# One 512-column matmul over operand and rest in up, up_2 and down, with half blocks of four output tiles

**Trace summary.** How to read it: one execution, slowest core, us unless ns; L and a number is a source line. 1 busy time by engine, 2 the same in 40 slices (tenths; PEclk the granted TensorE clock), 3 DMA queues, 4 the chain that set the end, 5 groups by cost and what they waited for, 6 DMA issues and landing times.

```text
span 2828.2 us, 47189 instructions
## 1 busy us (share of the span) xinstructions
PE 2718.1 (96%) x17766; PEld 2493.1 (88%) x17766; DVE 1782.5 (63%) x2302; ACT 1284.9 (45%) x1620; POOL 252.0 (9%) x181
## 2 busy tenths in 40 slices
PE   7999969999999999999999999899899999999997
PEld 7989969998999888888899999889878888889996
DVE  6555785654544567667674547997567767675444
ACT  4344554434433455554543434544445455444332
POOL 3000001230001100000000304510210000000010
PEclk9999989999999999999999999999999999999998
DMA  6554423555534555555555554445345565555553
GB/s 218 192 179 160 154 68 135 193 179 193 186 128 147 182 185 188 180 190 180 191 176 186 183 184 163 149 157 177 129 164 194 178 193 178 192 183 182 180 185 105
DMA packets 131690, 485.44 MB, mean 172 GB/s; under 512 B 14766, under 2 KB 14774, under 8 KB 131153
## 3 DMA queue, kind: packets, MB, share of 16 engines
q1 hardware_dynamic: 129744, 474.01, 51.2%
q0 software_dynamic: 1792, 9.18, 0.9%
HBM read 481.02 MB, written 2.11 MB: 171 GB/s over the span
## 4 chain that ended last, share of the span: by engine, by line
PE 88%; DVE 7%; ACT 2%; issue 1%; POOL 1%; DMA 0%; ACTq 0%; SPq 0%; DVEq 0%; POOLq 0%
PE ps L1539 87%; DVE w_lo L932 2%; PE ps L1847 1%; DVE acc L1352 1%; ACT w_hi L564 1%; DVE hbuf L1508 1%; DVE op_lo L979 1%; DMA raw<-in_weights 0%; DVE x_res L1511 0%; POOL sqb L499 0%; POOL sumsq L488 0%; POOL sumsq_w L488 0%; DVE proj L950 0%; POOL sqb L486 0%; DVE r_c L1113 0%
## 5 line engine op out<-in xcount | busy, mean ns | idle before, releaser
L932 DVE TENSOR_TENSOR w_lo<-raw,w_hi 128x1024 fp32r<-128x1024 f32 x900 | 1130.3, 1263 | 948.9 <-ACT w_hi L564 947.8
L564 ACT ACTIVATE w_hi<-raw 128x1024 fp32r<-128x1024 f32 x900 | 950.6, 1059 | 1253.3 <-PE ps L1539 1232.3
L1539 PE MATMUL ps<-op_hi,w_hi 128*128 128x256 f32 x2208 | 636.4, 288 | 38.2 <-DVE op_lo L979 19.2
L1539 PE MATMUL ps<-w_hi,op_hi 128*128 128x512 f32 x1664 | 655.2, 394 | 16.1 <-DVE op_lo L979 8.9
L1539 PE MATMUL ps<-w_lo,op_hi 128*128 128x512 f32 x1664 | 649.8, 390 | 0.0
L1539 PE MATMUL ps<-op_lo,w_hi 128*128 128x256 f32 x2208 | 628.7, 285 | 0.0
L1539 PE MATMUL ps<-op_hi,w_lo 128*128 128x256 f32 x2208 | 628.4, 285 | 0.0
L1539 PE MATMUL ps<-w_hi,op_lo 128*128 128x512 f32 x1664 | 515.0, 391 | 0.0
L1539 PEld LDWEIGHTS ps<-op_hi,w_hi 128*128 128x128 f32 x2208 | 427.9, 194 | 43.8 <-DVE w_lo L932 38.9
L1539 PEld LDWEIGHTS ps<-op_lo,w_hi 128*128 128x128 f32 x2208 | 427.9, 194 | 0.8 <-issue 0.2
L1539 PEld LDWEIGHTS ps<-op_hi,w_lo 128*128 128x128 f32 x2208 | 427.6, 194 | 0.0
(11 more groups left out here) (254 smaller groups left out, 2002.5 us busy)
## 6 DMA issues: line engine op xcount, KB each, us to landing
raw<-in_weights SPq DMA_DIRECT2D x900, 512.0 KB, 3.4
x_res<-in_x SPq DMA_DIRECT2D x1, 2048.0 KB, 8.4
x_res<-in_x POOLq DMA_DIRECT2D x1, 2048.0 KB, 8.0
mem_x<-in_mem POOLq DMA_DIRECT2D x1, 2048.0 KB, 9.7
out_x<-x_res POOLq DMA_DIRECT2D x8, 256.0 KB, 2.3
rel_rev<-rel_dram POOLq DMA_DIRECT2D x1, 1024.0 KB, 6.8
hg_con<-in_hg_consts POOLq DMA_DIRECT2D x1, 576.0 KB, 3.8
par<-in_params POOLq DMA_DIRECT2D x1, 546.0 KB, 9.2
```

The lines of the kernel that those rows point to most:

```text
L564: nc.scalar.activation(w_hi[:, s], raw[:, s], ACT.Copy).then_inc(hi_rounded, 1)
L932: TT(w_lo[:, s], raw[:, s], w_hi[:, s].bitcast(F32), ALU.subtract).then_inc(chunk_split, 1)
L1539: return nc.tensor.matmul(out, lhsT, rhs, start=start, stop=stop, skip_group_check=True)
```

**Timings so far.**

| | us | share of the span |
|---|---|---|
| median of 3 runs | 2828.94 | |
| the profiled execution's own time | 2830.06 | |
| its span in the trace | 2828.2 | |
| TensorE matmuls busy (PE) | 2718.1 | 96% |
| TensorE weight loads (PEld) | 2493.1 | 88% |
| VectorE busy (DVE) | 1782.5 | 63% |
| ScalarE busy (ACT) | 1284.9 | 45% |
| inside up, 1000 to 1440 us: PE, DVE, ACT busy | 440.0, 310.4, 221.2 | 100%, 71%, 50% of the stretch |
| inside down, 1450 to 1710 us: PE, DVE, ACT busy | 260.0, 133.7, 103.1 | 100%, 51%, 40% of the stretch |

**Computes.**

```python
h = rmsnorm(x, norm_w)
u = causal_dwconv(h @ w_up, conv_w, conv_b)      # 2048 -> 2*5632, width 3 over tokens
a, b = split(u, 2)
x = x + (silu(a) * b) @ w_down                   # 5632 -> 2048 (second block: rmsnorm of it, then added)
```

**Change tried.** The operand and its rest now lie side by side (`op`, `gu`: for each tile 256 tokens of hi, then 256 of lo). In up, up_2 and down, a tile of `w_hi` is loaded once and 512 columns, hi and lo, stream over it into the two halves of one bank; then `w_lo` is loaded and the 256 columns of hi are added to the second half. The halves are added when the bank is taken away. A bank so holds one output tile, and a block is four tiles wide: 22 half blocks of 8 chunks in up and up_2 (gate tiles and value tiles in turn), 4 half blocks of 22 chunks in down. down_2 keeps its form. The transposes and `up_tok` are gone, and the norm's factor is multiplied in by VectorE. ScalarE takes over the copy of the first half and the convolution's last tap. A chunk of a half block is loaded as 512 columns of two chunks in memory. The norm's sums in the up stages move from the end of the first block to the second half block.

```diff
     ("mem_v", 8, 2, KT, True, "act"), ("mem_q", 8, 2, KT, False, "dve"), ("mem_o", 8, 2, KT, False, "x"),
-    ("up", 8, 11, KT, True, "dve"), ("down", 8, 2, FT, False, "x"), ("conf", 4, 3, KT, False, "dve"),
+    ("up", 4, 22, KT, False, "dve"), ("down", 4, 4, FT, False, "x"), ("conf", 4, 3, KT, False, "dve"),
     ("pool", 4, 1, KT, False, "dve"), ("gated", 6, 3, KT, False, "dve"), ("out_2", 8, 2, KT, False, "act"),
-    ("up_2", 8, 11, KT, True, "dve"), ("down_2", 8, 2, FT, False, "act"),
+    ("up_2", 4, 22, KT, False, "dve"), ("down_2", 8, 2, FT, False, "act"),
 ]
...
-        op_hi = place("op_hi", [P, KT, TOK], F32R)
-        op_lo = place("op_lo", [P, KT, TOK], F32R)
+        op = place("op", [P, KT, 2, TOK], F32R)
+        op_hi, op_lo = op[:, :, 0], op[:, :, 1]
...
-        g_hi = inside("g_hi", [P, FT, TOK], 0, F32R)
-        g_lo = inside("g_lo", [P, FT, TOK], FT * KB, F32R)
-        up_tok = inside("up_tok", [P, 2, CW], 2 * FT * KB)
-        cg = inside("cg", [P, 2, TOK], 2 * FT * KB + 8 * KB)
-        cv = inside("cv", [P, 2, TOK], 2 * FT * KB + 10 * KB)
+        gu = inside("g", [P, FT, 2, TOK], 0, F32R)
+        g_hi, g_lo = gu[:, :, 0], gu[:, :, 1]
+        up = inside("up_s", [P, 4, UPAD + TOK], 2 * FT * KB)
+        cg = inside("cg", [P, 4, TOK], 2 * FT * KB + 16 * (UPAD + TOK))
+        cv = inside("cv", [P, 4, TOK], 2 * FT * KB + 16 * (UPAD + TOK) + 4 * KB)
...
+        def run_halves(eng, g, split, pieces, first, extra=None, loops=()):
+            def one(b, parity, before=None):
+                static = isinstance(b, int)
+                for k in range(SLOTS, g.chunks + SLOTS):
+                    if static:
+                        split(*divmod(g.first_chunk + g.chunks * b + k, SLOTS))
+                    else:
+                        split(g.first_chunk // SLOTS + g.chunks // SLOTS * b + k // SLOTS, k % SLOTS)
+                    if static and b == 0:
+                        first(k)
+                    else:
+                        pieces(*(divmod(b - 1, 2) if static else before), k, 1 - parity)
+                    if extra and static and b == g.blocks - 1:
+                        extra(k)
+            pairs = (g.blocks - 2) // 2 if loops is not None else 0
+            for b in range(2):
+                one(b, (g.first_block + b) % 2)
+            if pairs:
+                with eng.Fori(0, pairs) as m:
+                    with ExitStack() as inner:
+                        for steps, count in loops:
+                            inner.enter_context(steps.loop(m, pairs, 2 * count))
+                        for d in range(2):
+                            one(2 * m + (2 + d), (g.first_block + d) % 2, (m + d, 1 - d))
+            for b in range(2 + 2 * pairs, g.blocks):
+                one(b, (g.first_block + b) % 2)
...
+        def last_pieces(g, pieces):
+            return lambda k: pieces(g.blocks // 2 - 1, 1, k, (g.first_block + g.blocks - 1) % 2) if k < SLOTS + 8 else None
+        def two_sums(parity, i, n=2):
+            banks = ps[:, 4 * parity + 2 * i:4 * parity + 2 * i + n]
+            return banks[:, :, 0:TOK], banks[:, :, TOK:2 * TOK]
...
+            def half_blocks(g):
+                with sp.Fori(0, g.blocks // 2) as i:
+                    for h in range(2):
+                        for c in range(g.chunks):
+                            n = g.chunks * h + c
+                            s = n % SLOTS
+                            two = columns[:, bass.ds(g.first_chunk + 2 * g.chunks * i + 2 * c, 2)]
+                            src = two[:, :, h * 512:(h + 1) * 512]
+                            dst = raw[:, s].rearrange("p (c w) -> p c w", c=2)
+                            sp.wait_ge(chunk_split, g.first_chunk + 2 * g.chunks * i + (n - (SLOTS - 1)))
+                            sp.dma_start(dst, src).then_inc(raw_loaded[s], 16)
...
+                def keep(b, kind, parity):
+                    block_done(g, 2 * b + kind)
+                    act.wait_ge(conv_read, read0 + 2 * b + kind)
+                    first, _ = two_sums(parity, 0, 4)
+                    nc.scalar.activation(up[:, :, UPAD:UPAD + TOK], first, ACT.Copy).then_inc(first_kept, 1)
+                def taps(b, kind):
+                    buf = (cg, cv)[kind]
+                    act.wait_ge(up_scaled, turn * g.blocks + 2 * b + kind + 1)
+                    if kind == 0:
+                        act.wait_ge(operand_src, s0 + 4 * b)
+                    else:
+                        act.wait_ge(operand_ready, q0 + 4 * b)
+                    for t in range(4):
+                        ins = nc.scalar.activation(buf[:, t], up[:, t, UPAD:UPAD + TOK], ACT.Identity,
+                                                   scale=par[:, bass.ds(PCOL[w] + 4 * FT + kind * FT + t + 4 * b, 1)],
+                                                   bias=par[:, bass.ds(PCOL[bname] + kind * FT + t + 4 * b, 1)])
+                    ins.then_inc(tap_made, 1)
+                def gate(b):
+                    act.wait_ge(conv_read, read0 + 2 * b + 1)
+                    nc.scalar.activation(cg[:, :], cg[:, :], ACT.Silu).then_inc(silu_done, 1)
+                def high(b):
+                    act.wait_ge(operand_src, s0 + 4 * b + 4)
+                    nc.scalar.activation(g_hi[:, bass.ds(4 * b, 4)], cv[:, :], ACT.Copy).then_inc(operand_hi, 4)
+                def pieces(b, kind, k, parity):
+                    at_first = isinstance(b, int) and b == 0 and kind == 0
+                    if k == 4:
+                        keep(b, kind, parity)
+                    if at_first and k == 6:
+                        root(n)
+                    if k == (8 if at_first else 7):
+                        taps(b, kind)
+                    if kind == 0 and k == (11 if at_first else 10):
+                        gate(b)
+                    if kind == 1 and k == 11:
+                        high(b)
+                return pieces
+            gate = feed_forward(GM["up"], GM["down"], 0, 3, "conv_w", "conv_b")
+            run_halves(act, GM["up"], split, gate, by_slot(up_pair, SLOTS, range(4, 8)))
+            run_halves(act, GM["down"], split, lambda b, kind, k, parity: None, last_pieces(GM["up"], gate), extra=by_slot(in_2_pair, 14, range(6)), loops=None)
...
+                read0 = turn * (g.blocks + 1) + 1
+                def col(tap, kind, t, b):
+                    return par[:, bass.ds(PCOL[w] + (2 * tap + kind) * FT + t + 4 * b, 1)]
+                def gather(b, kind, parity):
+                    dve.wait_ge(first_kept, turn * g.blocks + 2 * b + kind + 1)
+                    _, second = two_sums(parity, 0, 4)
+                    TT(up[:, :, UPAD:UPAD + TOK], up[:, :, UPAD:UPAD + TOK], second, ALU.add).then_inc(dve_evac, 2)
+                def scale(b, kind):
+                    dve.wait_ge(dve_evac, g.first_evac + 4 * b + 2 * kind + 2)
+                    TT(up[:, :, UPAD:UPAD + TOK], up[:, :, UPAD:UPAD + TOK], spread(rstd[:, 1], 4), ALU.mult).then_inc(up_scaled, 1)
+                ts = {}
+                def conv(b, kind, tap):
+                    buf = (cg, cv)[kind]
+                    if tap:
+                        dve.wait_ge(tap_made, turn * g.blocks + 2 * b + kind + 1)
+                    for t in range(4):
+                        if tap == 0:
+                            steps.wait(ts[t])
+                        ins = STT(buf[:, t], up[:, t, tap:tap + TOK], col(tap, kind, t, b), buf[:, t], ALU.mult, ALU.add)
+                        if tap:
+                            ts[t] = steps.inc(ins)
+                        elif t == 3:
+                            ins.then_inc(conv_read, 1)
+                def product(b):
+                    dve.wait_ge(silu_done, turn * g.blocks // 2 + b + 1)
+                    dve.wait_ge(conv_read, read0 + 2 * b + 2)
+                    TT(cv[:, :], cg[:, :], cv[:, :], ALU.mult).then_inc(operand_src, 4)
+                def low(b):
+                    dve.wait_ge(operand_hi, q0 + 4 * b + 4)
+                    TT(g_lo[:, bass.ds(4 * b, 4)], cv[:, :], g_hi[:, bass.ds(4 * b, 4)].bitcast(F32), ALU.subtract).then_inc(operand_ready, 4)
+                def pieces(b, kind, k, parity):
+                    at_first = isinstance(b, int) and b == 0 and kind == 0
+                    if k == 5:
+                        gather(b, kind, parity)
+                    if at_first and k == 7:
+                        inverse_root(n)
+                    if k == (7 if at_first else 5):
+                        scale(b, kind)
+                    if k == (9 if at_first else 8):
+                        conv(b, kind, 1)
+                    if k == (10 if at_first else 9):
+                        conv(b, kind, 0)
+                    if kind == 1 and k == 10:
+                        product(b)
+                    if kind == 1 and k == 11:
+                        low(b)
+                def zeros():
+                    dve.wait_ge(operand_ready, q0)
```

(152 more changed lines are left out.)

**Effect.** New time over old: 0.9962, so close to no change.

The changed kernel took 2819.89 us (median of 8 runs, 2819.25 to 2821.90) beside 2829.86 us for the kernel before (8 runs, 2828.72 to 2832.77): a ratio of 0.9962, 95% interval 0.9953 to 0.9972. It is 10 us faster, less than half of the 23 us that were forecast, and 2820 us lies at the very edge of the forecast range.

A forecast was written before the change was run, and what follows sets the result against it. TensorE was taken to bound up, up_2 and down. About 20 us saved in the up stages and 9.5 us in down made 29; 6 us went back at the up starts: 2829 - 29 + 6 = 2806 us, between 2796 and 2820.

The forecast's parts named there:

- the new pace: In up, up_2 and down: a chunk's 8 matmuls of 512 and 8 of 256 columns would take 2.77 us.
- The transposes: In up and up_2: 16 transposes a block go, two groups of 0.87 us, 1.74 us in each of 22 blocks.
- The up chunks: In up and up_2: each chunk of weights would take 0.05 us more than the 2.72 us before.
- The down chunks: In down: 88 chunks would each take 0.11 us less than the 2.88 us before, 9.5 us together.
- The starts of the up stages: Last operand pair wanted at chunk 7 instead of 14; about 4 us lost in up_2, 6 us put down in all.
- The end of down: At the ends of down the forecast put down nothing, neither gain nor loss.
- The rival that was named: VectorE bursts around bank sums delay TensorE 1.5 us in each of 44 half blocks, about 2870 us; slower had chance 0.08.
- 80% was forecast: In up: VectorE's load would rise from 70% to about 80%, and should stay hidden with four chunks of slack.

**Why the forecast had the direction and not the size.**

The forecast took the transposes of TensorE out of both up stages, made a chunk of weights slightly dearer there and cheaper in down, gave 6 us back at the starts of the up stages, and came to 2806 us. The measured time was 2819.89 us beside 2829.86 us before, a gain of 10 us where 23 were forecast.

The step that failed is the new pace, "8 x (0.227 + 0.120) = 2.77 us" for a chunk of eight pairs of matmuls. It added the start-to-start distance of a steady stream of 512-column matmuls (226.7 ns) to that of a steady stream of 256-column ones (120.0 ns). The mixed stream did run at that sum, 346.7 ns a pair, but only for some 13 us of up and parts of the first half block of up_2. Elsewhere a pair took 353.3 ns in up and up_2 and 350.0 ns in down. That is the main cause of the small gain: a chunk of up cost 2.827 us, 0.107 us more than the 2.72 us before instead of 0.053 us more. Over 352 chunks this is 37.5 us against 39.7 us for the transposes, 3.5 us of which lay in the stages behind; with 1.5 us at their starts the two up stages together became 2.8 us longer by the trace. In down a chunk gave 0.08 us instead of 0.107 us, 7.0 us of the 9.5 us.

Term by term, each worked out from the two traces:

- The transposes: 39.7 us were taken away, forecast 38.3 (22 x 1.74). 20 of the 22 groups were in the up stages, where a block took 45.33 us, 1.81 us above its 16 chunks; the last of each stage stood in down and in down_2 with 1.74 us, which is why down_2, whose products did not change, became 1.8 us shorter.
- The up chunks: 37.5 us dearer, forecast 18 to 19.
- The down chunks: 7.0 us cheaper, forecast 9.5.
- The starts of the up stages: 6 us were put down because the last operand pair is wanted at chunk 7 instead of 14. TensorE stood 2.8 us instead of 1.6 us there in up and 17.5 instead of 15.2 us in up_2, with waits for the operand where it had waited for weights. Beyond the dearer pace up lost 0.4 us and up_2 1.1 us, 1.5 us in all, as a dearer chunk costs nothing where TensorE waits anyway.
- The end of down: nothing was put down, and conf became 3.8 us shorter. Before, the chain of waits after down ran through GpSimd's squares of the residual, and TensorE stood 2.5 us for the last of them and 0.7 us for an operand; both waits are gone. The code suggests why, and no run tests it: with half blocks only four output tiles of down are left for conf's slots and not eight.

The wait before, and none in the changed kernel between 1688 and 1790 us:

```profile
PE ps L1539 <- POOL sumsq_w L488: 2.5, 1, 2.5
```

That makes -39.7 + 37.5 - 7.0 + 1.5 - 3.8 = -11.5 us, and -10.7 us with the 0.8 us of stages that did not change, which is the difference of the two spans. So the pace alone took 21 of the 23 us, and it was luck that the other terms gave some back: the starts cost 4.5 us less than forecast, and the end of down, priced at nothing, gave 3.8 us.

The rival that was named, bursts of VectorE that reach TensorE (2870 us), did not occur. TensorE was busy for all of 350 us in the middle of up, and VectorE for 253 us of them, 72% where 80% was forecast. With hi and rest streamed apart, everything else as in the change, a chunk took 2.88 us in both stages and the kernel 2844.3 us, about what 24 matmuls of 120 ns give; a hidden wait for VectorE would have shown as a smaller rise.

Why the pace was 353.3 ns was tested in four ways. Adding the weights' rest into the other half of the bank left it as it was (2821.5 us), so it is no wait for the columns just written. Grouping the lengths in fours made up faster (2.807 us a chunk) and down slower (2.827 us), 2815.2 us in all, so alternation is not a cost by itself. With 512 columns in every matmul, the same stream took 226.7 ns a matmul in up and 233.3 ns in down, so the slower pace needs no change of length. With one matmul of 64 columns ahead of each half block, two of three half blocks of up_2 ran at 346.7 ns and one of three at 353.3 ns, so the same instructions take either pace, and a small interruption can change it. Shown is thus that the matmul stream has several steady paces, 2% apart, and that this accounts for the missing gain. Which event selects one, and why up kept the slower pace in that last run while up_2 did not, stays open.

The Trainium skill, "TensorE: Matmul & The Clock Gate", section "Back-to-back issue gap", says that in a stream of weight loads and matmuls the spacing "is set by *both* ops, pipelined through the 64-deep reorder window". The spacings here fit that, without showing it: each was above the streaming time, 120.0 ns for 256 columns and 226.7 or 233.3 ns for 512, where the columns at 2.4 GHz alone give 106.7 and 213.3 ns. The same section gives a roofline of about 131 ns for 512 columns and, for a matmul by itself, N/2.4 + 2.5 ns, 215.8 ns; no steady stream of 512-column matmuls in this kernel came under 226.7 ns, and here the measurement decides.

**What to carry to other kernels.**

When a stage is bound by TensorE and a change mixes matmul forms, price it per chunk with a margin of 2%: adding the distances of two pure streams gave the fastest of three observed paces, and 6.7 ns a pair in 352 chunks and 3.3 ns in 88, eight pairs each, came to 21 us. Compare the forms in columns and in instructions first: 24 short matmuls, 12 long ones and 16 mixed ones all stream 6144 columns here, 2.56 us at 2.4 GHz. What they took above that was 13 to 20 ns an instruction (an estimate from 2.88, 2.72, 2.80 and 2.83 us a chunk, and from 3.73 us for sixteen of 512 columns, which are 8192), so what is left for a regrouping is of that size. Streaming two operands over one loaded tile is worth it against short matmuls (24.5 us here). Against a stage that streamed 512 columns already it loses by itself (37.5 us in the two up stages) and paid here only with the transposes that it saved (39.7 us).

**What the runs showed of the hardware.**

- A steady stream of float32r matmuls, each with its weight load, ran at one of several paces and could keep it for hundreds of matmuls: 346.7, 350.0 or 353.3 ns a pair of 512 and 256 columns, 226.7 or 233.3 ns for 512 columns alone. The granted clock was 1.00 at every one of them.
- The slow stream of up repeats a fixed pattern: three pairs take 1060 ns with starts 241, 120, 236, 113, 233 and 117 ns apart. The fast one repeats 230 and 117 ns.
- A single matmul of 64 columns can switch the pace (22.30 or 22.72 us for a half block of up_2). It also changed across the norm's sums: in up 346.7 ns ended with them at 983 us and did not come back.
- A chunk loaded as 512 columns of each of two memory chunks landed later: over the 440 transfers that changed, the median time to landing went from 3.4 to 4.6 us, and over the 460 others it stayed at 3.3 to 3.4 us, at an unchanged DMA share (0.57 before, 0.56 after in up). TensorE shows no wait for a transfer. Single stages also move by 1 us between traces of the same code (mem_q: 3.3 and 4.2 us), so this is an observation and not an isolated price.
